# Accumulating transfers for the sum of two scan directions, in a diffusion backbone on eight cores

## The diff under test

The two scan directions are added by a transfer from GpSimd's queue that accumulates `U[:, 1]` onto `U[:, 0]` (groups 0 to 6). The transfer stands in the list of loads ahead of a named load, and waits for the scans of its group. The product with the gelu is made one step later, ahead of the next group's scans, and has a semaphore of its own, `y_at`. The last group keeps the add on VectorE. The bf16 copy of the convolution moves from ScalarE to VectorE, right behind the convolution.

```diff
-        LRU_STEP, CONV_STEP = 9, 6
-        slot_done = {"lru tiles": [(lru_at, LRU_STEP * DC)],
+        LRU_STEP, CONV_STEP = 6, 6
+        slot_done = {"lru tiles": [(lru_at, LRU_STEP * DC), (y_at, 2 * DC)],
...
+        ADDED = 16
...
-            PE.wait_ge(lru_at, LRU_STEP * (DC - 1))
+            PE.wait_ge(y_at, 2 * (DC - 1))
...
-            PE.wait_ge(lru_at, LRU_STEP * DC - 1)
+            PE.wait_ge(y_at, 2 * DC - 1)
...
+            PE.wait_ge(lru_at, LRU_STEP * DC)
...
-            PE.wait_ge(lru_at, LRU_STEP * DC)
+            PE.wait_ge(y_at, 2 * DC)
...
-                    ACT.wait_ge(lru_at, LRU_STEP * (dc - 3))
+                    ACT.wait_ge(y_at, 2 * (dc - 3))
...
-                ACT.wait_ge(conv_at, CONV_STEP * (dc + 1))
-                if dc >= 2:
-                    _, s_full, n = pair(("gate", (dc - 2) * 4 + 3))
-                    ACT.wait_ge(s_full, n)
-                ACT.activation(out=xcb[k][:], in_=xc[k][:], func=AF.Copy).then_inc(xcb_at, 1)
...
-                            ACT.wait_ge(lru_at, LRU_STEP * (dc - 1))
+                            ACT.wait_ge(y_at, 2 * (dc - 1))
...
+            def as_bf16(dc):
+                DVE.wait_ge(conv_at, CONV_STEP * (dc + 1))
+                if dc >= 2:
+                    b, n = banks.at["gate", (dc - 2) * 4 + 3]
+                    DVE.wait_ge(full[b], n + 1)
+                DVE.tensor_copy(out=xcb[dc % 2][:], in_=xc[dc % 2][:]).then_inc(xcb_at, 1)
...
-                DVE.wait_ge(lru_at, base + 6)
-                DVE.tensor_tensor(out=U[:, 0, :], in0=U[:, 0, :], in1=U[:, 1, :], op=ALU.add).then_inc(lru_at, 1)
-                DVE.wait_ge(lru_at, base + 7)
+
+            def product(dc):
+
+                U, G = iu[dc % 2], gy[dc % 4]
+                DVE.wait_ge(dirs_added, ADDED * (dc + 1))
+                DVE.wait_ge(gy_at, dc + 1)
+                DVE.tensor_tensor(out=yT[:, dc, :], in0=U[:, 0, :], in1=G[:], op=ALU.mult).then_inc(y_at, 2)
+
+            def last_product():
+                dc = DC - 1
+                U, G = iu[dc % 2], gy[dc % 4]
+                DVE.wait_ge(lru_at, LRU_STEP * dc + 6)
+                DVE.tensor_tensor(out=U[:, 0, :], in0=U[:, 0, :], in1=U[:, 1, :], op=ALU.add).then_inc(last_added, 1)
+                DVE.wait_ge(last_added, 1)
                 DVE.wait_ge(gy_at, dc + 1)
                 for tt in range(TT):
                     DVE.tensor_tensor(out=yT[:, dc, half(tt)], in0=U[:, 0, half(tt)], in1=G[:, half(tt)],
-                                      op=ALU.mult).then_inc(lru_at, 1)
+                                      op=ALU.mult).then_inc(y_at, 1)
 
             conv(0)
+            as_bf16(0)
             for dc in range(DC):
                 if dc + 1 < DC:
                     conv(dc + 1)
+                    as_bf16(dc + 1)
                 dve_mods(MOD_AT_LRU[dc], MOD_AT_LRU[dc + 1])
+                if dc > 0:
+                    product(dc - 1)
                 scans(dc)
+            last_product()
             dve_out(s, ("wlo",), 1.0, 2)
...
+            add_ahead_of = {("wix", 4): 0, ("wix", 5): 1, ("wix", 6): 2, ("wix", 7): 3, ("wig", 6): 4,
+                            ("mod", 38): 5, ("wlo", 0): 6}
             POOL.wait_ge(xtok_in[5], 16)
             for key in loads:
+                if key in add_ahead_of:
+                    dc = add_ahead_of[key]
+                    U = iu[dc % 2]
+                    POOL.wait_ge(lru_at, LRU_STEP * (dc + 1))
+                    POOL.dma_start(out=U[:, 0, :], in_=U[:, 1, :], accum_op=ALU.add).then_inc(dirs_added, 16)
```

More of the change, by code:

```diff
@@ L179, in build_program @@
         lru_at = sem("lru_at")
+        dirs_added = sem("dirs_added")
+        last_added = sem("last_added")
+        y_at = sem("y_at")
         sttok_at = sem("sttok_at")
@@ L1520, in scans @@
                 k = dc % 2
-                A, U, M, C, G = ra[k], iu[k], tm[k], xc[k], gy[dc % 4]
+                A, U, M, C = ra[k], iu[k], tm[k], xc[k]
                 base = LRU_STEP * dc
```

## The program it belongs to

```python
def rglru_block(xn, w_in, conv_w, conv_b, gate_w, gate_b, lam, w_out, h0):
    xb, yb = jnp.split(xn @ w_in, 2, axis=-1)
    xc = centred_dwconv(xb, conv_w, conv_b)
    xblk = xc.reshape(B, T, LRU_BLOCKS, LRU_BLOCK_W)
    gl = jnp.einsum('btnk,dgnkj->dgbtnj', xblk, gate_w).reshape(2, 2, B, T, D_RNN)
    gates = jax.nn.sigmoid(gl + gate_b[:, :, None, None, :])
    r, i = gates[:, 0], gates[:, 1]
    log_a = LRU_C * r * jax.nn.log_sigmoid(lam)[:, None, None, :]
    a = jnp.exp(log_a)
    u = jnp.sqrt(-jnp.expm1(2.0 * log_a)) * (i * xc[None])
    hf, hf_last = linear_scan(a[0], u[0], h0f[:, 0], False)
    hb, hb_last = linear_scan(a[1], u[1], h0f[:, 1], True)
    y = (hf + hb).astype(xn.dtype) * jax.nn.gelu(yb)
    return y @ w_out, jnp.stack([hf_last, hb_last], axis=1)
```

## Baseline

| | |
|---|---|
| time, median of 3 (lowest, highest) | 1428.87 us (1428.07, 1506.91) |
| the profiled execution, its time and its span | 1428.42 us, 1427.4 us |
| TensorE, VectorE, ScalarE busy over the span | 90%, 39%, 38% |
| VectorE and ScalarE busy in 383 to 402 us | 17.54 and 17.51 of 19 us |
| TensorE busy in 383 to 402 us | 15.78 of 19 us |
| share of the DMA engines, 383 to 402, 402 to 420, 420 to 438 us | 1.02, 0.82, 1.03 |
| first taps of a convolution start (VectorE, L1511) | 335.31, 354.49, 372.44, 391.62, 409.27, 428.30 us |
| first output weights (`wlo`) issued, the other three | 435.79, 447.21 us |

### Its profile

How to read it: one execution, slowest core, us unless ns; L and a number is a source line. 1 busy time by engine, 2 the same in 40 slices (tenths; PEclk the granted TensorE clock), 3 DMA queues, 4 the chain that set the end, 5 groups by cost and what they waited for, 6 DMA issues and landing times.

```text
span 1427.4 us, 21377 instructions; the slowest of 8 cores (1421.8 to 1427.4 us)
## 1 busy us (share of the span) xinstructions
PE 1289.6 (90%) x7667; PEld 639.7 (45%) x7667; DVE 555.7 (39%) x932; ACT 548.2 (38%) x720; POOL 119.9 (8%) x229
## 2 busy tenths in 40 slices
PE   3799999956667999999999999998899999999996
PEld 2344444422223434444444444454666544444443
DVE  2411112347887521212333222258555443112234
ACT  3611111369996631111341112154688744111122
POOL 2111100001111100000001111110000010000000
PEclk9899999977777999999999999999899999999998
DMA  8999870217898954641338999950200347452002
GB/s 191 169 172 163 140 117 8 37 30 88 108 144 123 167 112 80 104 85 30 64 57 141 167 149 149 172 86 15 60 2 2 60 67 120 82 105 42 0 16 104
DMA packets 41662, 133.14 MB, mean 93 GB/s; under 512 B 7704, under 2 KB 10960, under 8 KB 41432
## 3 DMA queue, kind: packets, MB, share of 16 engines
q0 software_dynamic: 33168, 119.81, 52.1%
q1 hardware_dynamic: 7664, 11.73, 2.4%
q10 hardware_dynamic: 728, 0.23, 0.1%
HBM read 245.22 MB, written 6.32 MB: 176 GB/s over the span
## 4 chain that ended last, share of the span: by engine, by line
PE 76%; ACT 10%; DVE 7%; issue 5%; ACTq 1%; DMA 1%; DVEq 0%
PE pss L557 40%; PE pss L590 20%; PE pss L910 3%; PE pss L768 3%; PE pss L935 2%; PE pss L866 2%; PE pss L653 2%; ACT s_hT L1052 2%; DVE s_xn L1386 1%; PE pss L474 1%; PE pss L666 1%; ACT s_ra L1158 1%; ACT s_ra L1152 1%; ACT s_tm L1163 1%; ACT s_PT L1239 1%
## 5 line engine op out<-in xcount | busy, mean ns | idle before, releaser
L557 PE MATMUL pss<-s_hT,s_unit 128*128 128x512 bf16 x2816 | 617.3, 381 | 8.3 <-ACT s_hT L1052 5.4
L557 PEld LDWEIGHTS pss<-s_hT,s_unit 128*128 128x128 bf16 x2816 | 274.3, 98 | 339.1 <-issue 15.9
L590 PE MATMUL pss<-s_act,s_unit 128*128 128x512 bf16 x1408 | 308.6, 379 | 0.0
L1471 DVE TENSOR_TENSOR s_act<-s_sg,pss 128x512 bf16<-128x512 f32 x176 | 120.5, 687 | 468.8 <-PE pss L557 436.9
L1099 ACT ACTIVATE s_sg<-pss 128x512 f32<-128x512 f32 x176 | 104.4, 596 | 455.1 <-PE pss L557 455.0
L590 PEld LDWEIGHTS pss<-s_act,s_unit 128*128 128x128 bf16 x1408 | 137.2, 98 | 162.3
L1034 ACT ACTIVATE s_sq<-s_xT 128x512 bf16<-128x512 f32 x104 | 63.8, 628 | 274.9 <-DVE s_xT L1403 266.8
L1403 DVE SCALAR_TENSOR_TENSOR s_xT<-pss,s_coefg,s_xT 128x512 f32<-128x512 f32 x96 | 70.7, 749 | 208.0 <-PE pss L590 184.2
L1239 ACT ACTIVATE s_PT<-pss,s_maskb 128x1024 bf16<-128x1024 f32 x96 | 103.3, 1113 | 27.2 <-PE pss L910 26.3
L1902 POOL DMA_DIRECT2D s_unit<-ffn_w_gu x88 | 46.8, 540 | 520.9 <-PE pss L557 206.5
L653 PE MATMUL pss<-s_hT,s_unit 128*128 128x512 bf16 x256 | 67.9, 431 | 9.0 <-ACT s_hT L1052 7.4
(11 more groups left out here) (164 smaller groups left out, 848.9 us busy)
## 6 DMA issues: line engine op xcount, KB each, us to landing
s_unit<-ffn_w_gu POOLq DMA_DIRECT2D x88, 512.0 KB, 10.0
s_unit<-mod_w POOLq DMA_DIRECT2D x72, 512.0 KB, 12.0
s_unit<-ffn_w_down POOLq DMA_DIRECT2D x32, 704.0 KB, 8.0
s_xtok<-xin SPq DMA_DIRECT2D x8, 512.0 KB, 10.8
s_unit<-lru_w_in POOLq DMA_DIRECT2D x16, 256.0 KB, 6.3
y<-s_ytok SPq DMA_DIRECT2D x8, 512.0 KB, 3.3
s_unit<-att_w_qkv POOLq DMA_DIRECT2D x6, 512.0 KB, 16.2
s_unit<-lru_w_out POOLq DMA_DIRECT2D x4, 512.0 KB, 8.6
```

The source lines that it names most:

```text
L557: mm = PE.matmul(ps[b][:], sv[:, dc, g, :], hT[:, dc, half(tt)], start=(dc == 0), stop=(dc == DC - 1))
L590: mm = PE.matmul(ps[b][:], sv[:, fc, :], act[tt][:, fc, :], start=(fc == 0), stop=(fc == FC - 1))
L1471: DVE.tensor_tensor(out=act[tt][:, j, :], in0=sg[k % 4][:], in1=p[:], op=ALU.mult).then_inc(prod_at[f], 1)
```

## Forecast, written ahead of the run

The recurrent block's loop, shared by VectorE and ScalarE, was taken to set the end. Gains of 8 to 11 us against losses of 8 to 12 sum near zero, perhaps 1 us faster: 1427 us, range 1416 to 1444.

## On the chip

New time over old: 1.0094, so slower.

The changed kernel takes 1441.95 us (median of 4 runs, 1440.65 to 1445.23), the kernel before 1428.66 us beside it: 1.0094 times as long, with a 95% interval of 1.0081 to 1.0107. The change costs 13.3 us. The ratios, and the spans of cores given at the end, leave out disturbed runs such as the kernel before's 1506.91 us.

A forecast was written before the change was run, and what follows sets the result against it.

The forecast's parts named there:

- the products were to wait 3 to 4 us each for the landing: Recurrent block, steps after groups 0, 2 and 4: transfer queued behind modulation weights, 3 to 4 us of waiting expected there.
- GpSimd also holds weights back behind each add: GpSimd's load list: first output weights start some 7 us later, costing 1 to 3 us at the stage's end.
- The term for the output weights: End of the recurrent stage: output weights start some 7 us later, a loss of 1 to 3 us.
- Seven steps were to give back 8 to 11 us: Recurrent loop: VectorE and ScalarE relieved, so seven steps gain 8 to 11 us if no new waits arise.
- The add's 1.23 us a step: Recurrent loop, VectorE: the direction add removed, 1.23 us a step in seven steps.
- Neither total: The recurrent block's two forecast sums: gain of 8 to 11 us and losses of 8 to 12 us.
- Steps of 17.8 and 19.1 us: Recurrent loop before the change: steps alternate between about these lengths; VectorE would then need 16.5 to 17.0 us.
- 1.7 us taken off each wait: Long recurrent steps: VectorE's old wait for ScalarE's root, 1.7 us, counted as no loss within the new 3 to 4 us.
- The copy was to cost VectorE 0.6 to 1.1 us: Recurrent loop: VectorE's added copy to bf16, estimated at 0.6 to 1.1 us, bounded above by the add.
- The rival: Recurrent block: half-rate transfer, every product waiting 3 us or more, late weights stopping TensorE; 1445 us, no separate chance given.
- The half rate: Rival's claim for GpSimd's queue: the accumulating transfer runs at half the plain transfer rate.

## Review

### Why the prediction missed the direction

The forecast was a sum near zero, perhaps 1 us faster; measured were 13.3 us slower. The measured time lies inside the forecast range (1416 to 1444 us), near its upper end, but the range was built on other costs than the ones that were paid.

**The main cause.** The change puts GpSimd's weight list into the loop. VectorE's scans release the transfer, the product and ScalarE's next gates wait for it, and six modulation weights that TensorE and VectorE need two steps later stand behind it in the list. Taken apart, with the moved copy and the later product kept:

| what is kept of the transfers | time, us | over no transfers |
|---|---|---|
| none, VectorE adds | 1421.04 | |
| bytes alone: 512 KB transfers that nothing reads, further back in the list, where they hold no weights back in time | 1420.81 | -0.2 |
| GpSimd's waits for the scans alone | 1431.73 | +10.7 |
| those waits and the bytes | 1437.92 | +16.9 |
| all (the change) | 1441.95 | +20.9 |

The 20.9 us stand against a gain of about 7 us from the rest of the change, which makes the 13.3 us lost. The bulk is weights that arrive late because the waits for the scans hold them back (10.7 us), made later by the bytes of the transfer ahead of them (6.2 us more). The last 4.0 us are the difference between the transfer on the path, with its add off VectorE, and beside it; they are a difference of runs, not the size of one wait. By the intervals of the runs, each of these differences is good to about 3 us, and that of the bytes alone to about 4 us.

**After groups 0, 2 and 4 the products were to wait 3 to 4 us each for the landing.** The landing was about as forecast: median 7.4 us, 5.1 to 12.0, where 3.3 to 12.0 us had been read from plain transfers. But the products waited only 6.0 us together in the loop, never more than 1.67 us at once. The waiting was there, in another row: VectorE waited 19.1 us for the modulation weights, 4.88, 5.07 and 9.12 us at once.

**GpSimd also holds weights back behind each add.** This was seen and priced only for the output weights, at 1 to 3 us. That is the step that failed: the modulation weights stood at nothing, and the hold alone cost 10.7 us, with TensorE waiting 18.4 us for them. The term for the output weights itself was about right: TensorE waited 4.8 us for them (2.7 before), and VectorE 1.32 us behind that. In the changed kernel 28.3 us pass from the scans that release the load to VectorE's use of the modulation weights. Behind it come product and scans, so that two steps can't be shorter than release, load, product and scans: 394.90 - 354.12 = 40.8 us against 37.1 us before.

At the old pace the same waits hid in slack. Put alone into the kernel before, they made VectorE wait 1.23, 1.28 and 4.62 us for weights, most of which came out of later waits for ScalarE, and the time stayed at 1428.85 us. The changed loop is faster and needs the weights sooner. It also has more work behind them: from the use of the weights to the end of the scans VectorE took 390.41 - 380.37 = 10.0 us there, and 391.58 - 379.46 = 12.1 us in the changed loop with the waits alone, where the add and the product stand in between. That is a reading of two traces; no run has the waits with the moved copy and the product at its old place.

Other places in the list did not mend it. With four of the adds behind more weights TensorE's wait for weights fell to 0.4 us, but the products waited 32.6 us, and the kernel took 1443.49 us. With transfers of 64 columns at these places (which leave out most of the sum) the products still waited 22.0 us, and the kernel took 1430.69 us, 9.7 us over no transfers. So the loop's wait for a busy queue has a price of its own there, without late weights, and the full transfers add 12.8 us to it.

**Seven steps were to give back 8 to 11 us without new waits.** The size is near, the split was wrong. With all transfers out, 7.4 us came back by the medians (1421.04 against 1428.48 us). The copy moved alone gives 6.3 us of them (1422.17 us), although it adds 0.71 us a step to VectorE there: VectorE had been waiting for ScalarE, 15.1 us together for the root in the kernel before and 7.5 us in that run. Its last step shrank from 461.12 - 442.72 = 18.4 us to 457.56 - 443.65 = 13.9 us; the wait for the root there fell from 4.72 to 1.44 us. The add's 1.23 us a step never came out: with transfers of 64 columns in the places of the change and the add gone from VectorE the kernel took 1431.07 us and VectorE waited 18.1 us for weights; with the add on VectorE and only the waits kept it took 1431.73 us and VectorE waited 8.6 us. The time saved turned into waiting.

Neither total follows from its terms. Steps of 17.8 and 19.1 us against 16.5 to 17.0 us give 10 to 14 us over seven steps, not 8 to 11. Three waits of 3 to 4 us and 1 to 3 us for the output weights make 10 to 15 us of loss, or 5 to 10 us with 1.7 us taken off each wait, not 8 to 12. With every term in full the sum is still near zero, so this is not what turned the sign.

**The copy was to cost VectorE 0.6 to 1.1 us.** Measured 0.694 us. The Trainium skill, page "VectorE: DVE Perf Modes", section "The perf-mode tier table (the rule you actually need)", says that a copy with all operands in SBUF gets a faster mode than a two-operand op on fp32; this trace agrees, 694 ns for the copy of 1024 columns against 1225 ns for the add of as many in the kernel before.

**The rival.** It named the right mechanism beside a wrong one: 1445 us from a transfer at half rate with every product waiting, and late weights stopping TensorE. The half rate was not seen in the landing times, median 7.4 us against 12.2 us for the modulation weights; the late weights were. The Trainium skill, page "DMA: Bandwidth & Descriptors", section "SWDGE vs HWDGE vs iDMA", says that an accumulating transfer can only be issued by GpSimd; every one here was, and no run tries another engine. Here all the weights of this block come from GpSimd too; whether weights issued by another engine would escape the hold was not tested.

### What to carry to other kernels

Taking work off an engine is not free when the transfer that replaces it goes into a list that must stay in order: an instruction that waits for a result of the loop makes every load behind it wait as well. Work out for each such place release plus load plus the work behind it, and compare that with the period of the loop as it will be after the gain, not as it is. Try the parts of a change one at a time: here one part was worth 6 us, and the other took three times as much away.

### What the runs showed of the hardware

Seven transfers of 512 KB (3.67 MB) more cost nothing that can be seen as long as nothing waited for them and no weights were held behind them (1420.81 against 1421.04 us), although the DMA engines were busy 0.90 of the time from 340 to 470 us even without them, and 0.93 with them. A high DMA share did not mean that bytes set the time. Behind the waits for the scans, which first let the queue run empty, the same bytes cost 6.2 us.

A short transfer can wait nearly as long as a long one. With four of the seven adds moved behind more weights, accumulating transfers of 64 columns took 2.2 to 13.1 us to land over all eight cores, the medians of the cores 2.5 to 5.6, and those of 1024 columns 4.8 to 14.4, medians 6.3 to 9.1. So most land sooner when they are short, but the longest hardly do; that they wait behind the loads ahead of them in the queue is the likely reading, which no run isolates.

With the waits or the transfers in the loop the cores drift apart. The spans of the eight cores in one execution differ by 5 us in the kernel before, by 8 us in the run without transfers, by 15 us with the waits alone in the changed loop, by 16 us in the change and by 18 us with the transfers of 64 columns behind more weights (medians over the runs). The waits alone in the kernel before leave it at 6 us. The time is that of the slowest core, so the spread is paid: of the 10.7 us that the waits cost in the changed loop, the mean core shows 7.7 us (1423.3 against 1415.6 us). Which core is slow and why stays open.
